# Head 0's inverted blocks: the store ahead of the next weight slot, and VectorE's use of their return behind two low parts

## The chip, the cores and the metric

One Trainium2 chip, all 8 cores. Each core computes the last 128 rows of its own window of the sequence, and the cores exchange nothing. The metric is the device time of the slowest core in microseconds (us). Before the change its median over three runs is 616.74 us.

## The reference, cut to what matters

```python
hn = rms_norm(x, norm_g)                        # (1024, 1024)
proj = hn @ w_in                                # all heads' columns
# 6 heads of gated delta rule; per head and chunk:
a_mat = where(strict, einsum('id,jd->ij', k*beta, k) * decay, 0)
t_mat = a_mat + eye                             # its inverse is wanted
u = triangular_solve(t_mat, v*beta);  w = triangular_solve(t_mat, k*beta*exp(gc))
# scan over the chunks: state, output
# 6 heads of mLSTM, and 4 heads of cross-attention:
probs = softmax(xq @ mem_k.T * HEAD_DIM**-0.5);  o_mem = (probs @ mem_v) * silu(x_z)
h = x + concat(o_gdn, h_mlstm, o_mem) @ w_out
out = rms_norm(h, final_norm_g)
```

## The kernel before

Weights pass through four slots of 1024 x 256 columns: SyncE's queue loads one (`w_raw`), ScalarE rounds it to a high part (`w_hi`), VectorE subtracts to get the low part (`w_lo`, four instructions for each slot), and TensorE multiplies in three terms. A slot is loaded again once TensorE is done with the slot four before it. Between the projections TensorE does the steps of the heads. For each delta-rule head the 16x16 diagonal blocks of `t_mat` are inverted by VectorE (`inverted`, 64 blocks at once, one to a partition); the result is stored to DRAM (`inverse`), loaded back with tokens on partitions (`by_rows`) and masked into place (`masked_back`). Head 0 does this while TensorE projects slots 6 to 8 (query columns of the cross-attention and of the delta rule); slot 9 holds the keys and values of head 1, which TensorE takes next. The softmax of the cross-attention (`x_most` on VectorE, then ScalarE) and the convolutions `query(0)` and `query(1)`, which wait for the last projection of slot 8, stand in the same stretch of VectorE's program.

Of the kernel before, what the change touches and what calls it, by code (L numbers as in the profile page):

```python
# [129 lines left out]
def last_unit(slot):  # L130

    if slot < FIRST_OUT:
        return max(i for i, u in enumerate(UNITS) if u[0] == slot) + 1
    return ALL_UNITS + slot - FIRST_OUT + 1
# [73 lines left out]
def plan(p):  # L208

    first, ends = phase_units(p)[0], ends_of(p)  # L210
    steps = STEPS if p + 1 < GH else STEPS[:STEPS.index("r0")]
    fill = FILL_LAST if p == GH - 1 else FILL if p else FILL_0
    share = ends[-1] / sum(fill.get(s, 0) for s in steps)
    out, done = {}, 0.0
    for s in STEPS:
        done = ends[-1] if s == "end" or s not in steps else min(ends[-1], done + share * fill.get(s, 0))
        ticks = int(done + 0.01)
        out[s] = (ticks, first + sum(e <= ticks for e in ends), first + sum(e < ticks for e in [0] + ends[:-1]))
    return out
# [20 lines left out]
def build(nc, x, live, away, mem, norm_g, w_in, conv_w, a_log, dt_bias, gdn_g, i_bias, f_bias, mlstm_g,  # L240
          mem_g, w_kv, w_out, final_g, out, cut, inverse):
    ctx = ExitStack()
    with ctx:
# [11 lines left out]
        def sem(name):  # L255
            return ctx.enter_context(nc.semaphore(name))
# [161 lines left out]
        S = {n: sem(n) for n in names}  # L418
# [72 lines left out]
        def _(sp):  # L491
# [77 lines left out]
            def loads(units):  # L569

                while nxt[0] < FIRST_OUT + RING and last_unit(nxt[0] - RING) <= units:
                    load(nxt[0])
                    nxt[0] += 1
# [3 lines left out]
            def cut_out(h):  # L577
                sp.wait_ge(S["g_cut"], h + 1)
                sp.dma_start(by_tokens(cut), by_rows[:, :, :]).then_inc(S["g_cut_out"], 16)
                sp.wait_ge(S["g_cut_out"], 16 * (h + 1))  # L580
                if h:
                    sp.wait_ge(S["g_att"], h)
                sp.dma_start(b_pairs[:, :, :], cut).then_inc(S["g_blocks"], 16)
# [2 lines left out]
            cut_out(0)  # L586
            for h in range(GH):
                cum = plan(h)
                loads(cum["d1"][1] if h else last_unit(5))
                sp.wait_ge(S["g_binv"], h + 1)  # L590
                sp.dma_start(inverse, b_inv[:, :, :]).then_inc(S["g_binv_out"], 16)
                sp.wait_ge(S["g_binv_out"], 16 * (h + 1))
                sp.dma_start(by_rows[:, :, :], by_tokens(inverse)).then_inc(S["g_back"], 16)
                loads(cum["s6"][1])
                if h + 1 < GH:
                    cut_out(h + 1)
# [433 lines left out]
        def _(dve):  # L1030
# [11 lines left out]
            def lo_quarters(upto, most=QUARTERS * len(SLOTS)):  # L1042

                upto = min(upto, quarters[0] + most)
                while quarters[0] < upto:
                    s, q = divmod(quarters[0], QUARTERS)
                    dve.wait_ge(w_hi_done, s + 1)
                    at = (slice(0, P), s % RING, slice(q * KT // QUARTERS, (q + 1) * KT // QUARTERS),
                          slice(0, GATES if SLOTS[s][0] == GATE else WCOLS))
                    low = w_hi[:, s, q * KT // QUARTERS:(q + 1) * KT // QUARTERS, GATES:2 * GATES] if SLOTS[s][0] == GATE else w_lo[at]  # L1050
                    ins = dve.tensor_tensor(low, w_raw[at], w_hi[at].bitcast(F32), ALU.subtract)  # L1051
                    if q == QUARTERS - 1:
                        ins.then_inc(w_split, 1)
                    quarters[0] += 1

            def split_lo(s):
                lo_quarters(QUARTERS * (s + 1))
# [128 lines left out]
            def m_tables():  # L1186

                dve.wait_ge(S["gate_m_tab"], 1)
                chain.done(dve.tensor_scalar(tab[:, GH:, T_X, :], tab[:, GH:, T_X, :], SCALE, None, ALU.mult))
                dve.wait_ge(S["gate_exp"], 3)  # L1190
                dve.tensor_copy(wacc[:, :], tab[:, GH:, T_L, OWN - 1])
                chain.done(dve.tensor_tensor(wend[:, :, :], tab[:, GH:, T_F, :], tab[:, GH:, T_X, :], ALU.mult))
                for c in range(OWN - 2, -1, -1):
                    dve.tensor_tensor(wend[:, :, c], wend[:, :, c], wacc[:, :], ALU.mult)
                    chain.done(dve.tensor_tensor(wacc[:, :], wacc[:, :], tab[:, GH:, T_L, c], ALU.mult))
                dve.sem_inc(S["tables"], 1)

            def x_most():

                dve.wait_ge(S["x_sc"], 2)  # L1200
                chain.done(dve.tensor_reduce(sm[:, 29, 0:XH], ps[:, 2:4, :].rearrange("p a (h m) -> p (a h) m", h=2),
                                             AX.X, ALU.max))
                dve.tensor_scalar(sm[:, 30, 0:XH], sm[:, 29, 0:XH], -SCALE, None, ALU.mult).then_inc(S["x_nb"], 1)
# [131 lines left out]
            def new_values(h):  # L1335
                for half in range(2):
                    c4 = slice(4 * half, 4 * half + 4)
                    dve.wait_ge(S["g_vt"], 2 * h + half + 1)
                    dve.tensor_tensor(vcs[h % 2][:, c4, :], ps[:, 4 + half, :].rearrange("p (c t) -> p c t", c=4),
                                      over(sm[:, 4, c4], P), ALU.mult).then_inc(S["g_nv"], 1)  # L1340

            def inverted(h):

                chain.done(dve.tensor_copy(b_inv[:, :, :], block_ident[:, :, :]))
                dve.wait_ge(S["g_blocks"], 16 * (h + 1))
                for k in range(BLOCK - 1):
                    below = BLOCK - 1 - k
                    row = b_inv[:, k, 0:k + 1].unsqueeze(1).broadcast_to([NC * BLOCKS, below, k + 1])
                    column = b_pairs[:, k, k + 1:BLOCK].unsqueeze(2).broadcast_to([NC * BLOCKS, below, k + 1])
                    step = block_step[:, 0:below * (k + 1)].rearrange("p (i j) -> p i j", i=below)  # L1350
                    chain.done(dve.scalar_tensor_tensor(out=step, in0=column, scalar=-1.0, in1=row,  # L1351
                                                        op0=ALU.mult, op1=ALU.mult))
                    target = b_inv[:, k + 1:BLOCK, 0:k + 1]
                    ins = dve.tensor_tensor(target, target, step, ALU.add)
                    if k < BLOCK - 2:
                        chain.done(ins)
                ins.then_inc(S["g_binv"], 1)
# [13 lines left out]
            def masked_back(h):  # L1371

                dve.wait_ge(S["g_back"], 16 * (h + 1))
                dve.tensor_tensor(minvs[h % 2][:, :, :].rearrange("p c (g j) -> p c g j", g=BLOCKS),
                                  by_rows[:, :, :].unsqueeze(2).broadcast_to([P, NC, BLOCKS, BLOCK]),
                                  block_mask[:, :, :].unsqueeze(1).broadcast_to([P, NC, BLOCKS, BLOCK]), ALU.mult)\
                    .then_inc(S["g_m"], 1)

            def blocks(h, cum):

                if h == 0:
                    split_lo(6)
                    new_values(0)
                    inverted(0)
                    split_lo(7)
                    m_tables()
                    split_lo(8)
                    masked_back(0)
                    x_most()
                    query(0)  # L1390
                    query(1)
                    split_lo(9)
                    x_divided()
                    next_keys(0)
                    spare(cum, "d1", "d2", 0)
                    return
                new_values(h)
                finish_b(h - 1)
                if h % 2 == 0:
                    query(h)  # L1400
                    query(h + 1)
                spare(cum, "vt", "d1", 4 * (h % 2))
                if h == GH - 1:
                    dve.wait_ge(S["x_silu"], 1)
                    ox_z = own[:, O_XZ:O_XZ + XW]
                    dve.tensor_tensor(ox_z, ox_z, own[:, O_XQ:O_XQ + XW], ALU.mult).then_inc(S["mixed"], 1)
                inverted(h)
                next_keys(h)
                spare(cum, "d1", "d2", 0)
                if h == GH - 1:  # L1410
                    split_lo(FIRST_OUT)
                masked_back(h)
# [51 lines left out]
            def gdn(h):  # L1464
                vc = vcs[h % 2]
                cum = plan(h)
                if h:
                    finish_a(h - 1)

                blocks(h, cum)  # L1470
                minv = minvs[h % 2]

# [612 lines left out]
```

## Time and profile before

| | |
|---|---|
| median of 3 runs | 616.74 us (615.26 to 616.84) |
| the profiled execution's own time | 615.19 us |
| its span on the slowest core, core 1 | 613.5 us |
| spans of cores 0 to 7 | 609.4, 613.5, 610.5, 607.2, 607.1, 610.6, 613.2, 609.6 us |
| granted TensorE clock, mean of core 1 | 0.968 (0.975 to 0.983 on the others) |
| busy on core 1: PE, DVE, ACT | 560.4, 390.3, 311.4 us |
| share of the last chain: PE, DVE, DMA | 72%, 13%, 5% |

PE is TensorE, DVE is VectorE, ACT is ScalarE, SPq is SyncE's DMA queue. A granted clock of 1.0 is 2.4 GHz. The profile shows one execution; "L1051" is line 1051 of the kernel. Times in a row are from the start of the span.

### The profile page before, as it was taken

The numbers are of one execution on the slowest core, as the hardware profiler recorded it, in microseconds if no ns is written. First come the engines' busy times: TensorE is split into PE (matmuls) and PEld (weight loads), VectorE is DVE, ScalarE is ACT, GpSimd is POOL, SyncE is SP. The second block draws the span as 40 slices with busy tenths as digits, with TensorE's granted clock in tenths as the row PEclk, the third lists the DMA queues.
The fourth block names the chain that finished last, engine by engine and source line by source line (L and its number), as shares of the span: only waits on it lengthen the run. The fifth ranks groups of instructions, "written<-read, shape, count | busy, mean of one in ns | idle before, by whom it ended". The sixth has DMA issues, their size and how long they took to land.

```text
span 613.5 us, 12342 instructions; the slowest of 8 cores (607.1 to 613.5 us)
## 1 busy us (share of the span) xinstructions
PE 560.4 (91%) x5075; PEld 507.4 (83%) x5075; DVE 390.3 (64%) x968; ACT 311.4 (51%) x645; POOL 45.9 (7%) x75
## 2 busy tenths in 40 slices
PE   7669989949999999999999999899999998998974
PEld 4457789938899888998889988799888998998863
DVE  5666598442835678536965566755689637766784
ACT  5647754314647345761636724366446555354641
POOL 6221000000000100100001010010100101000000
PEclk9669998969999999999999999999999999999998
DMA  7832044540330434300250042220333501324620
GB/s 177 264 117 70 1 146 137 140 145 1 106 103 1 138 82 129 85 2 1 82 143 1 3 138 78 78 71 2 115 101 74 143 2 36 114 76 135 208 72 34
DMA packets 75578, 54.43 MB, mean 89 GB/s; under 512 B 16561, under 2 KB 73728, under 8 KB 75522
## 3 DMA queue, kind: packets, MB, share of 16 engines
q1 hardware_dynamic: 75522, 53.64, 31.0%
q8 instruction: 40, 0.66, 0.5%
q14 instruction: 16, 0.13, 0.1%
HBM read 52.32 MB, written 1.31 MB: 87 GB/s over the span
## 4 chain that ended last, share of the span: by engine, by line
PE 72%; DVE 13%; DMA 5%; ACT 5%; issue 3%; SPq 2%; POOL 0%; DVEq 0%; POOLq 0%; ACTq 0%
PE ps L1589 28%; PE ps L1583 22%; DVE w_lo L1051 5%; PE ps L2028 2%; ACT w_hi L739 2%; PE ps L1740 2%; DMA x_in<-in_x 2%; PE ps L1604 1%; PE ps L2035 1%; DMA by_rows<-inverse 1%; PE ps L2008 1%; PE ps L1997 1%; PE ps L1888 1%; PE ps L2001 1%; DMA inverse<-b_inv 1%
## 5 line engine op out<-in xcount | busy, mean ns | idle before, releaser
L1589 PE MATMUL ps<-w_hi,xn_hi 128*128 128x256 f32 x512 | 151.7, 296 | 0.0
L1589 PE MATMUL ps<-w_lo,xn_hi 128*128 128x256 f32 x512 | 147.9, 289 | 0.0
L1589 PE MATMUL ps<-w_hi,xn_lo 128*128 128x256 f32 x512 | 147.7, 288 | 0.0
L1051 DVE TENSOR_TENSOR w_lo<-w_raw,w_hi 128x512 fp32r<-128x512 f32 x172 | 111.5, 684 | 10.0 <-ACT w_hi L739 9.5
L1583 PE MATMUL ps<-xn_hi,w_hi 128*128 128x512 f32 (+1 forms) x240 | 92.2, 384 | 14.2 <-DVE w_lo L1051 14.2
L1589 PEld LDWEIGHTS ps<-w_hi,xn_hi 128*128 128x128 f32 x512 | 97.4, 190 | 0.8 <-DVE w_lo L1051 0.3
L1589 PEld LDWEIGHTS ps<-w_hi,xn_lo 128*128 128x128 f32 x512 | 97.3, 190 | 0.6
L1589 PEld LDWEIGHTS ps<-w_lo,xn_hi 128*128 128x128 f32 x512 | 97.5, 190 | 0.2
L1583 PE MATMUL ps<-xn_lo,w_hi 128*128 128x512 f32 (+1 forms) x240 | 91.0, 379 | 0.0
L1583 PE MATMUL ps<-xn_hi,w_lo 128*128 128x512 f32 (+1 forms) x240 | 90.9, 379 | 0.0
L739 ACT ACTIVATE w_hi<-w_raw 128x2048 fp32r<-128x2048 f32 (+1 forms) x44 | 82.3, 1876 | 5.1 <-DMA w_raw<-in_w_out 4.7
L1583 PEld LDWEIGHTS ps<-xn_hi,w_hi 128*128 128x128 f32 x240 | 46.3, 193 | 22.4 <-DVE w_lo L1051 15.0
L1583 PEld LDWEIGHTS ps<-xn_hi,w_lo 128*128 128x128 f32 x240 | 46.2, 193 | 7.8
L1583 PEld LDWEIGHTS ps<-xn_lo,w_hi 128*128 128x128 f32 x240 | 46.3, 193 | 7.2
L1529 DVE TENSOR_SCALAR zed<-ps,sm 128x128 f32<-128x128 f32 x48 | 16.9, 351 | 51.6 <-PE ps L2028 51.6
L777 ACT ACTIVATE kend<-ps,wend 128x128 f32<-128x128 f32 x42 | 15.2, 362 | 53.0 <-PE ps L1589 53.0
L762 ACT ACTIVATE raw<-ps 128x512 f32<-128x512 f32 x24 | 14.3, 596 | 53.2 <-PE ps L1583 53.2
L1124 DVE SCALAR_TENSOR_TENSOR kc<-raw,params,kc 128x1024 f32<-128x1024 f32 x18 | 23.1, 1284 | 7.2 <-ACT kc L821 6.8
L1351 DVE SCALAR_TENSOR_TENSOR block_step<-b_pairs,b_inv 64x15 f32<-64x15 f32 (+7 forms) x90 | 17.8, 198 | 11.9 <-DMA b_pairs<-cut 8.9
L771 ACT ACTIVATE own<-ps 128x256 f32<-128x256 f32 x16 | 6.2, 384 | 35.5 <-PE ps L1589 35.5
L1526 DVE SCALAR_TENSOR_TENSOR rhs<-ps,tab,vc 128x128 f32<-128x128 f32 x42 | 14.6, 348 | 14.9 <-PE ps L2016 14.9
L2028 PE MATMUL ps<-rhs,minv_t 128*128 128x128 f32 x84 | 17.8, 293 | 6.9 <-DVE rhs L1526 6.7
(328 smaller groups left out, 1067.6 us busy)
## 6 DMA issues: line engine op xcount, KB each, us to landing
w_raw<-in_w_in SPq DMA_DIRECT2D x19, 1024.0 KB, 6.3
w_raw<-in_w_in SPq DMA_DIRECT2D x24, 512.0 KB, 5.3
x_in<-in_x SPq DMA_DIRECT2D x8, 512.0 KB, 6.2
w_raw<-in_w_mem_kv SPq DMA_DIRECT2D x4, 1024.0 KB, 7.7
w_raw<-in_w_out SPq DMA_DIRECT2D x8, 512.0 KB, 5.2
w_raw<-in_w_out SPq DMA_DIRECT2D x4, 640.0 KB, 4.9
x_in<-in_mem SPq DMA_DIRECT2D x2, 512.0 KB, 6.0
w_raw<-in_w_out SPq DMA_DIRECT2D x4, 256.0 KB, 4.9
```

Source lines behind the costliest of these rows:

```text
L739: act.activation(w_hi[:, s % RING, :, cols], w_raw[:, s % RING, :, cols], ACT.Copy).then_inc(w_hi_done, 1)
L762: act.activation(raw[:, b, LEAD + half * HALF:LEAD + (half + 1) * HALF], ps[:, bank, :], ACT.Copy)\
L777: act.activation(kend[:, part % 2, :], ps[:, bank, 0:P], ACT.Copy, scale=wend[:, n, part:part + 1])
L1051: ins = dve.tensor_tensor(low, w_raw[at], w_hi[at].bitcast(F32), ALU.subtract)
L1124: ins = dve.scalar_tensor_tensor(out=dst, in0=raw[:, b, FIRST + tap:FIRST + tap + SEQ], scalar=params[:, col:col + 1], in1=dst, op0=ALU.mu ...
L1351: chain.done(dve.scalar_tensor_tensor(out=step, in0=column, scalar=-1.0, in1=row, op0=ALU.mult, op1=ALU.mult))
L1526: dve.scalar_tensor_tensor(out=rhs[:, c % 2, :], in0=ps[:, 2, 0:P], scalar=tab[:, h, T_NE, c:c + 1], in1=vc[:, c, :], op0=ALU.mult, op1=AL ...
L1529: dve.tensor_scalar(zed[:, c % 2, :], ps[:, 3, 0:P], sm[:, late_row(h) if c < OWN else weight_row(h), c:c + 1], None, ALU.mult)\
L1583: return pe.matmul(dst, (wh, wh, wl)[term][:, k, :], (xh, xl, xh)[term][:, k, :], start=(j == 0), stop=(j == UNIT - 1))
L1589: return pe.matmul(dst, (xh, xh, xl)[term][:, k, :], (wh, wl, wh)[term][:, k, :], start=(j == 0), stop=(j == UNIT - 1))
L1740: mm = pe.matmul(ps[:, 4 + half, (c % 4) * P:(c % 4 + 1) * P], kc[:, c, :], kc[:, c, :], start=(c % 4 == 0), stop=(c % 4 == 3), skip_group ...
L2028: pe.matmul(ps[:, 3, 0:P], minv_t[:, c, :], vc[:, 0, :] if c == 0 else rhs[:, c % 2, :], start=True, stop=True).then_inc(S["g_y"], 1)
```

## The change

For head 0 alone, SyncE's queue holds slot 9 (`last_unit(5)`: slots up to 9) back until the store of the inverted blocks has been issued, and slots 10 and on until `by_rows` has returned. VectorE takes the low part of slot 9 directly behind that of slot 8, then `x_most()`, then `masked_back(0)` and the two `query` calls.

```diff
             for h in range(GH):
                 cum = plan(h)
-                loads(cum["d1"][1] if h else last_unit(5))
+                loads(cum["d1"][1] if h else last_unit(4))
                 sp.wait_ge(S["g_binv"], h + 1)
                 sp.dma_start(inverse, b_inv[:, :, :]).then_inc(S["g_binv_out"], 16)
+                if h == 0:
+                    loads(last_unit(5))
                 sp.wait_ge(S["g_binv_out"], 16 * (h + 1))
                 sp.dma_start(by_rows[:, :, :], by_tokens(inverse)).then_inc(S["g_back"], 16)
+                if h == 0:
+                    sp.wait_ge(S["g_back"], 16)
                 loads(cum["s6"][1])
...
                     m_tables()
                     split_lo(8)
+                    split_lo(9)
+                    x_most()
                     masked_back(0)
-                    x_most()
                     query(0)
                     query(1)
-                    split_lo(9)
                     x_divided()
```

## Rows read from the trace of the kernel before

**Rows 1.** Timeline, core 1, VectorE and ScalarE: start, us, engine, line, what [idle before].

```profile
111.71 2.50 DVE L1051 TENSOR_TENSOR w_lo<-w_raw,w_hi 128x512 fp32r<-128x512 f32 x4
123.09 1.23 DVE L1374 TENSOR_TENSOR odd<-by_rows,block_mask 128x1024 f32<-128x1024 f32 x1 [8.89 <-DMA by_rows<-inverse]
128.28 2.49 DVE L1051 TENSOR_TENSOR w_lo<-w_raw,w_hi 128x512 fp32r<-128x512 f32 x4
...
115.17 1.91 ACT L739 ACTIVATE w_hi<-w_raw 128x2048 fp32r<-128x2048 f32 x1 [0.33 <-DMA w_raw<-in_w_in]
```

**Rows 2.** TensorE's waits, 118 to 150 us, core 1, then core 0: total, times, longest.

```profile
PE ps L1583 <- DVE w_lo L1051: 8.4, 1, 8.4
...
PE ps L1583 <- DVE w_lo L1051: 5.6, 1, 5.6
```

**Rows 3.** The chain that ended last, core 1: start us, us, what.

```profile
130.83 5.97 PE ps L1583 x15
...
143.56 10.21 PE ps L1583 x45
```

## The prediction

> TensorE bounds this kernel, and in the stretch of the change it stands still for VectorE. On core 1 it has finished slot 8 at about 122.4 us and waits 8.4 us for the low part of slot 9; on core 0 it waits 5.6 us at the same place [rows 2]. ScalarE had the high part of slot 9 ready at 115.17 + 1.91 = 117.1 us, and VectorE had been free since 114.2, but it stood at the masking of the returned blocks for 8.89 us, then did the maximum and the two queries, and began the low part only at 128.28 [rows 1]. On core 0 the return was not what held it: the queries, which need TensorE's own last product of slot 8, stand ahead of the low part.
>
> With the change the low part of slot 9 runs at about 117.1 to 119.6 us, ahead of TensorE's need at 122.4, so the whole wait goes, 8.4 us on core 1 and 5.6 on core 0 [rows 1, 2]. The idle time also cost clock: right after it 15 products took 5.97 us, 0.40 each, while 45 of the same kind later took 10.21, 0.23 each [rows 3]; 15 x 0.17 is 2.6 us more. That makes 11.0 us on core 1 and about 8.2 on a core like core 0. Core 1 was 4.1 us longer than core 0, so the cores should end closer together and the slowest gains some 9.5 us.
>
> The maximum now comes before the masking, at about 119.6, so the softmax is ready for TensorE earlier. The store leaves when the inversion ends, not behind 1 MB of weights, and slots 10 and 11, held for the return, are not needed before slot 9's four units are done. I expect no new stop from either, and from there on TensorE sets the pace, so the gain should last to the end.
>
> The strongest way to a slower kernel: the return, now under slot 9's load, comes so late that slots 10 to 12 queue up behind it and TensorE stops for one of them and restarts at the lower clock, which would give about 620 us.
>
> I predict 607.2 us, with a range of 604.0 to 611.5. Faster by over 0.3%: 0.93; within 0.3%: 0.04; slower by over 0.3%: 0.03.

## The result, and the profile after

The changed kernel takes 608.44 us in the median (607.19 to 609.71), against 616.0 us for the kernel before in the same comparison: a ratio of 0.9878, interval 0.9849 to 0.9906, so 1.2% faster. A few executions of the kernels further down took 3 to 10% longer, with a lower granted clock on some cores, and the times and means given there leave them out. The profiled execution took 608.04 us; its slowest core is now core 7, with a span of 606.3 us, and core 1, from which the rows of before come, has 605.3 us.

VectorE and ScalarE around slot 9, core 1 after the change, against rows 1 (start us, us, engine, line, what, idle before it):

```profile
113.16 2.50 DVE L1055 TENSOR_TENSOR w_lo<-w_raw,w_hi 128x512 fp32r<-128x512 f32 x4
117.28 2.50 DVE L1055 TENSOR_TENSOR w_lo<-w_raw,w_hi 128x512 fp32r<-128x512 f32 x4 [1.62 <-ACT w_hi L743]
121.53 1.23 DVE L1205 TENSOR_REDUCE sm<-ps 128x4 f32<-128x1024 f32 x1 [1.75 <-PE ps L1794]
122.86 1.22 DVE L1378 TENSOR_TENSOR odd<-by_rows,block_mask 128x1024 f32<-128x1024 f32 x1
...
115.33 1.91 ACT L743 ACTIVATE w_hi<-w_raw 128x2048 fp32r<-128x2048 f32 x1 [0.27 <-DMA w_raw<-in_w_in]
123.92 0.28 ACT L771 ACTIVATE qraw<-ps 128x131 f32<-128x131 f32 x1 [4.32 <-PE ps L1587]
```

The low part of slot 9 starts at 117.28 instead of 128.28 us and now waits only for its high part. It is done at 119.78, ahead of TensorE's last product of slot 8 at 123.9. The masking (`odd`) comes at 122.86 and waits for nothing.

The DMA queue of core 1 after the change:

```profile
108.54 0.47 SPq L591 DMA_DIRECT2D inverse<-b_inv  x1
109.05 1.24 SPq L504 DMA_DIRECT2D w_raw<-in_w_in  x2
110.54 1.10 SPq L595 DMA_DIRECT2D by_rows<-inverse  x1
115.57 0.99 SPq L529 DMA_DIRECT2D w_raw<-in_w_in  x2
```

The queue does what the diff says: the return is in by 115.57, when the next slot goes out. Before the change it came at about 123.

One stretch can be cut out of every trace in the same way: from the start of ScalarE's copy of slot 8's last unit to that of slot 9's last unit. The windows view of it, core 1 before and then core 1 after (stretch, us, busy PE, PEld, DVE, ACT, POOL with counts, granted clock, DMA share, GB/s):

```profile
122.45:160.48 38.03, 29.65 (x258) 24.57 (x259) 18.34 (x33) 14.21 (x22) 0.00 (x0) 0.87 0.21 61
```

```profile
123.92:151.01 27.09, 27.09 (x258) 22.59 (x257) 13.68 (x27) 14.10 (x23) 0.00 (x0) 1.00 0.17 45
```

The same 258 matrix instructions took 38.03 us at a mean granted clock of 0.87, and take 27.09 at 1.00 without a gap. Core 0 before and after, where the return had never been late:

```profile
120.94:156.15 35.21, 29.62 (x258) 24.51 (x259) 15.92 (x30) 14.10 (x23) 0.00 (x0) 0.90 0.16 40
```

```profile
120.26:147.34 27.08, 27.08 (x258) 22.57 (x257) 13.67 (x27) 14.10 (x22) 0.00 (x0) 1.00 0.17 41
```

So core 1 gains 10.9 us in this stretch and core 0 gains 8.1. TensorE has no wait in it on any of the eight cores. In the chain that ended last, the restart of rows 3 is gone too. Core 1 after:

```profile
121.49 5.82 PE ps L1587 x35
127.31 0.87 PE ps L1920 x8
128.19 4.12 PE ps L1587 x18
```

These 35 products are the last 20 of slot 8 and the first 15 of slot 9 in one piece. In core 0's chain of before, the 20 alone took 2.40 us, so the 15 now take about 3.4 us, where they took 5.97.

### The profile page after: what moved, and what is told of

Read it like the earlier page. It is cut to its first block, busy times and chain, and to the rows that moved or that the text cites. A ratio compares the mean times of both kernels' runs of the same rounds, so it can differ in the third digit from the quotient of the medians.

```text
span 606.3 us, 12343 instructions; the slowest of 8 cores (601.4 to 606.3 us)
## 1 busy us (share of the span) xinstructions
PE 559.9 (92%) x5075; PEld 506.3 (84%) x5075; DVE 390.2 (64%) x968; ACT 311.1 (51%) x645; POOL 44.8 (7%) x75
## 4 chain that ended last, share of the span: by engine, by line
PE 67%; DVE 16%; ACT 5%; DMA 5%; issue 4%; SPq 2%; POOL 0%; DVEq 0%; POOLq 0%; ACTq 0%
PE ps L1593 26%; PE ps L1587 18%; DVE w_lo L1055 6%; ACT w_hi L743 2%; PE ps L2032 2%; PE ps L1744 2%; PE ps L1892 2%; DMA x_in<-in_x 2%; DVE block_step L1355 2%; DVE b_inv L1358 1%; PE ps L1608 1%; PE ps L2039 1%; DMA w_raw<-in_w_in 1%; DVE kc L1128 1%; DMA b_pairs<-cut 1%
## 5 line engine op out<-in xcount | busy, mean ns | idle before, releaser
L1542 DVE SCALAR_TENSOR_TENSOR state<-state,tab,ps 128x128 f32<-128x128 f32 x36 | 12.5, 348 | 18.1 <-PE ps L2039 17.9
```

The costliest lines, as they stand in the source:

```text
L1542: ins = dve.scalar_tensor_tensor(out=state[:, :], in0=state[:, :], scalar=tab[:, h, T_L, c:c + 1], in1=ps[:, 6, 0:P], op0=ALU.mult, op1=AL ...
```

## The experiments

The question is which of the two halves of the change made the gain, and what the stretch was made of. Theory A: the place of slot 9's low part in VectorE's program. Rival B: the order of the store, the loads and the return in SyncE's queue. All four kernels ran on one chip beside the kernel before (615.83 us, median of 19 runs). This table gives the stretch on each core, worked out by subtracting the start times of ScalarE's two copies in each trace:

| stretch in us, cores 0 to 7 | |
|---|---|
| before | 35.21, 38.03, 35.17, 34.95, 34.89, 35.18, 37.48, 34.49 |
| changed kernel | 27.08 to 27.09 on all eight |
| VectorE's order alone | 27.08 to 27.09 on all eight |
| queue alone | 34.81, 34.74, 35.03, 35.38, 34.94, 35.19, 34.73, 35.13 |
| low part ahead of the queries only | 28.89, 33.98, 28.90, 34.14, 28.90, 29.75, 28.89, 34.25 |
| TensorE's wait filled | 33.00, 33.00, 32.99, 33.01, 33.31, 33.00, 32.98, 34.00 |

### VectorE's order alone

```diff
                     split_lo(8)
+                    split_lo(9)
+                    x_most()
                     masked_back(0)
-                    x_most()
                     query(0)
                     query(1)
-                    split_lo(9)
```

> VectorE's new order with SyncE's queue as before the change. The stretch compared is from ScalarE's copy of slot 8's last unit to its copy of slot 9's last unit: 34.5 to 38.0 us on the eight cores before the change, 27.1 us on every core after it. Theory A (the place of slot 9's low part in VectorE's program is the cause): the stretch is 27.1 us on every core although the return of the inverted blocks may still come at about 123 us on some cores, and the time is that of the changed kernel, 607 to 610 us. Rival B (the order of the store and the loads is what counts): the late return still holds VectorE, the cores where it is late keep a stretch above 30 us, and the time is 612 us or more.

Measured: 607.46 us, ratio 0.986, interval 0.9831 to 0.9889, which overlaps that of the whole change. On its core 1 the return was as late as before:

```profile
116.55 2.50 DVE L1051 TENSOR_TENSOR w_lo<-w_raw,w_hi 128x512 fp32r<-128x512 f32 x4 [2.68 <-ACT w_hi L739]
119.73 1.22 DVE L1201 TENSOR_REDUCE sm<-ps 128x4 f32<-128x1024 f32 x1 [0.69 <-PE ps L1790]
120.99 0.17 DVE L1203 TENSOR_SCALAR sm<-sm 128x4 f32<-128x4 f32 x1
123.00 1.23 DVE L1374 TENSOR_TENSOR odd<-by_rows,block_mask 128x1024 f32<-128x1024 f32 x1 [1.83 <-DMA by_rows<-inverse]
```

```profile
122.13:149.22 27.09, 27.09 (x258) 22.59 (x257) 14.66 (x27) 14.10 (x23) 0.00 (x0) 1.00 0.31 89
```

The masking waited 1.83 us for a return at 123.0, and TensorE did not notice: its stretch is 27.09 us, with no wait in it. This is theory A's number, and B's "above 30 us on the cores where it is late" did not come.

### The queue alone

```diff
-                loads(cum["d1"][1] if h else last_unit(5))
+                loads(cum["d1"][1] if h else last_unit(4))
                 sp.wait_ge(S["g_binv"], h + 1)
                 sp.dma_start(inverse, b_inv[:, :, :]).then_inc(S["g_binv_out"], 16)
+                if h == 0:
+                    loads(last_unit(5))
...
+                if h == 0:
+                    sp.wait_ge(S["g_back"], 16)
```

> SyncE's queue as in the change, VectorE's order as before it. Theory A: the two queries, which need slot 8's last product, still stand ahead of slot 9's low part, so TensorE waits 5.6 us on every core and the stretch is about 35 us everywhere; only the 8.4 and 7.7 us of the two cores with a late return fall to 5.6, so the time is 611 to 616 us. Rival B: the stretch falls to 27 to 30 us and the time to 607 to 610 us.

Measured: 615.38 us, ratio 0.9991, interval 0.997 to 1.0012: no difference clear of the noise. Its slowest core, core 7, VectorE and then TensorE's waits from 118 to 150 us:

```profile
115.00 1.23 DVE L1378 TENSOR_TENSOR odd<-by_rows,block_mask 128x1024 f32<-128x1024 f32 x1 [1.69 <-DMA by_rows<-inverse]
...
121.94 0.28 DVE L1330 TENSOR_SCALAR qt<-qraw,params 128x128 f32<-128x128 f32 x1 [1.27 <-ACT qraw L771]
...
124.66 2.49 DVE L1055 TENSOR_TENSOR w_lo<-w_raw,w_hi 128x512 fp32r<-128x512 f32 x4
```

```profile
PE ps L1587 <- DVE w_lo L1055: 5.6, 1, 5.6
```

The masking is over at 116.2, long before TensorE is done with slot 8, and still the low part starts at 124.66, behind the two queries. The queries wait for ScalarE's copy of slot 8's last product, so from TensorE's last product it is always the copy, two queries (2.7 us) and four subtractions (2.5 us): 5.6 us, on every one of the eight cores. The queue change does shave the longest stretches (at most 35.4 us in this trace, where two cores of the kernel before had 38.0 and 37.5), but the time of the slowest core did not move measurably.

### The low part ahead of the queries only

```diff
                     masked_back(0)
                     x_most()
+                    split_lo(9)
                     query(0)
                     query(1)
-                    split_lo(9)
```

> As the kernel before, with slot 9's low part moved ahead of the two queries only: the masking of the returned blocks and the maximum still come first. The queue is as before the change. Theory A with its two parts: on cores where the return lands before about 117 us the stretch is 27.1 us; on cores where it lands at 122 to 123 us VectorE masks, takes the maximum and splits for 1.2 + 1.2 + 2.5 = 4.9 us after it, TensorE waits about 5 us, and the stretch is 32 to 35 us. The time is set by those cores if there are any, 609 to 613 us. If only the queries counted, the stretch would be 27.1 us on every core; if only the return counted, it would stay above 34 us everywhere.

Measured: 612.3 us, ratio 0.9953, interval 0.9934 to 0.9971, about two fifths of the whole change's gain. The traces show why it is a part only. VectorE's timeline on core 0, where the return was early, and then on core 7, where it was late:

```profile
114.31 1.23 DVE L1374 TENSOR_TENSOR odd<-by_rows,block_mask 128x1024 f32<-128x1024 f32 x1 [1.48 <-DMA by_rows<-inverse]
118.70 1.23 DVE L1201 TENSOR_REDUCE sm<-ps 128x4 f32<-128x1024 f32 x1 [3.16 <-PE ps L1790]
119.96 0.17 DVE L1203 TENSOR_SCALAR sm<-sm 128x4 f32<-128x4 f32 x1
120.04 2.49 DVE L1051 TENSOR_TENSOR w_lo<-w_raw,w_hi 128x512 fp32r<-128x512 f32 x4
```

```profile
121.36 1.22 DVE L1374 TENSOR_TENSOR odd<-by_rows,block_mask 128x1024 f32<-128x1024 f32 x1 [7.61 <-DMA by_rows<-inverse]
...
123.83 2.49 DVE L1051 TENSOR_TENSOR w_lo<-w_raw,w_hi 128x512 fp32r<-128x512 f32 x4
```

TensorE's wait in the stretch, core 0 and then core 7:

```profile
PE ps L1583 <- DVE w_lo L1051: 1.5, 1, 1.5
```

```profile
PE ps L1583 <- DVE w_lo L1051: 4.4, 1, 4.4
```

The late cores (1, 3 and 7) behaved as expected: TensorE waits 3.9 to 4.4 us, the stretch is 34.0 to 34.3. The four early cores missed the forecast of 27.1 us: they have 28.9, with a wait of 1.5 us. Core 5, whose return landed at 120.2 us, lies between: a wait of 2.3 us and 29.75. The piece left out of the forecast is the maximum: it waits for TensorE's attention scores (3.16 us idle on core 0), and the low part stood behind it. So three things held the low part back in the kernel before, one behind the other: the return, the scores and the queries. Each has to be passed, and the full order passes all three.

### TensorE's wait filled with idle products

```diff
                         if part == 0:
                             pe.wait_ge(w_split, s + 1)
# ahead of it:
+                        if part == 0 and s == len(BEFORE):
+                            for d in range(44):
+                                pe.matmul(ps[:, 4, 0:WCOLS], xn_hi[:, d % KT, 0:P], xn_lo[:, d % KT, 0:WCOLS],
+                                          start=True, stop=True)
```

> The kernel before with 44 more products of 256 columns on TensorE, whose result nobody reads, just ahead of its wait for slot 9's low part (44 x 0.12 = 5.3 us at the full clock, in a wait of 5.6 us). Theory of the clock (the stretch is 8 us longer than after the change for a wait of 5.6 us because the engine restarts at half clock): the granted clock stays at 1.0 through the stretch, which falls from about 35 to about 32.7 us on the cores with a wait of 5.6 us. Rival (the 2.5 us beyond the wait are other waits): the stretch stays at about 35 us. On a core with a wait of 8.4 us some 3 us of idle time are left, and its stretch should fall from 38.0 to about 35.5 us if that idle time costs no clock.

Measured: 611.13 us, ratio 0.9924, interval 0.9894 to 0.9955. Core 0:

```profile
120.81:153.81 33.00, 32.65 (x302) 27.90 (x301) 15.92 (x30) 14.11 (x22) 0.00 (x0) 1.00 0.14 33
```

VectorE does the same work here as in the kernel before (15.92 us busy in both), and the low part comes no earlier; only TensorE is kept busy until then. The granted clock stays at 1.00 where it was 0.90, and the stretch falls from 35.21 to 33.00. On six cores the stretch is 27.1 us of work and 5.9 us of unused products and waiting, without a restart. That leaves 2.2 us on core 0 for the lost clock. The part of the forecast for a core with a wait of 8.4 us was not put to the test: the latest return of this trace, on core 7 at 121.0 us, left 1.4 us idle, with a stretch of 34.00 and the clock at 1.00. The kernel gained more than the stretch: on the mean of the eight cores the stretch gained 2.5 us and what comes behind it 1.5. The second part was not expected, and is taken up below.

## Why the prediction was right, and where it was off

**TensorE waited for the low part of slot 9, and nothing else.** Right. The kernel is faster because VectorE now makes the low part of slot 9 before TensorE asks for it. The wait was 8.4 us on core 1 and 5.6 on core 0, and it is gone on every core. From ScalarE's copy of slot 8's last unit to that of slot 9's, the mean of the eight cores fell from 35.7 to 27.1 us. With VectorE's new order alone, and the queue as it was, this stretch is the same 27.1 us on all eight cores, and the kernel took 607.46 us; the whole change takes 608.44.

**The return is not what held the low part on core 0, and the new queue order brings no stop.** Right. Of the two halves of the change, only the order on VectorE matters. With the queue change alone the kernel took 615.38 us against 615.83, which is no difference clear of the noise, and TensorE still waited 5.6 us on all eight cores. The earlier return (115.6 instead of 123 us on core 1) is worth nothing once the low part stands ahead of it: with the order alone the masking waited until 123.0 us on core 1, and TensorE's stretch was the same 27.09 us. The slower outcome that the forecast feared, a return so late behind slot 9's load that the next slots' loads pile up, did not come: the return took 4.9 to 6.8 us from issue to landing, and from 122 to 215 us no core's TensorE waited for weights.

**The idle time also cost clock, 2.6 us.** Right in kind and size. On core 1 the stretch shrank by 38.03 - 27.09 = 10.94 us (forecast 11.0), on core 0 by 35.21 - 27.08 = 8.13 (forecast 8.2), for waits of 8.4 and 5.6 us. The profile before shows a mean granted clock of 0.87 and 0.90 in the stretch, part of it at 1.2 GHz and the rest at 2.4 GHz (on core 1 0.50 from 131 to 135 us and 1.00 from 137 to 139); after the change it is 1.00, which is 2.4 GHz throughout. With the wait left in place and filled with 44 unused products, the clock stayed at 1.00 and core 0's stretch fell from 35.21 to 33.00 us. Behind the wait of 8.4 us the first ten products of 512 columns started 0.43 us apart, later ones 0.23. The Trainium skill ("TensorE: Matmul & The Clock Gate", "Part 1: The HAM clock gate") says that the array's clock falls to half when the engine has been idle and rises after it has been busy, and gives start-to-start times of 0.427 us and 0.216 us for such products at the two clocks. By that rule the trace agrees in this stretch: the fall follows the wait. Elsewhere in these traces the length of the stop did not decide it, as the last section tells.

**The softmax gets earlier because the maximum moves ahead of the masking, at about 119.6 us.** Half missed. On core 1 the maximum came at 121.5, since it waits 1.75 us for TensorE's scores, and ScalarE's exponentials stand behind its copy of slot 8 at 123.9. They started 1.65 us earlier than before (124.10, not 125.75). On core 0, where the return had not been late, they stood directly behind that copy before and after. TensorE did not wait for them in either kernel. The same oversight spoilt a forecast of an experiment: with the low part ahead of the queries but behind the maximum, the cores with an early return were expected to lose their wait and kept 1.5 us of it.

**The slowest core gains about 9.5 us, and the gain lasts to the end.** This is the step whose size was off. The ratio gives 616.0 x 0.0122 = 7.5 us. The 9.5 lies between the 11.0 us of core 1 and the 8.2 of core 0, and no sum was given for it. The forecast of 607.2 us is closer to the measured 608.4 than the gain is, because it started from 616.74 us and the comparison had 616.0; that part is luck. The cores do end closer together, 601.4 to 606.3 us instead of 607.1 to 613.5. In the two profiled executions the mean span of the eight cores fell from 610.1 to 603.8 us, 6.4 us. The parts are: the stretch 8.6 us shorter (35.7 to 27.1 in the mean), the time ahead of it 0.9 us longer (121.6 to 122.5), and the time behind it 1.3 us longer (452.9 to 454.2). The time ahead lies almost wholly before the first changed instruction (at about 105 us), and moves as much from core to core: 119.9 to 122.9 us before, 120.3 to 124.6 after. In the time behind it two things grew, and by estimate they make up about the 1.3 us. One is a low part that comes late once more, in a later head: TensorE waited 0.9 us for it in the mean of the eight cores before and 1.55 after. The slowest core after the change shows it (TensorE's waits, 320 to 410 us, then VectorE):

```profile
PE ps L1587 <- DVE w_lo L1055: 2.3, 1, 2.3
```

```profile
367.69 0.17 DVE L1355 SCALAR_TENSOR_TENSOR block_step<-b_pairs,b_inv 64x15 f32<-64x15 f32 x1 [4.96 <-DMA b_pairs<-cut]
```

It is the same pattern: VectorE stands at a load from DRAM for 4.96 us, and a low part of TensorE's stands behind it. Before the change, core 0 had 3.21 us and core 1 4.23 us at that place, and TensorE waited 0.5 and 1.5 us. In the kernel with the filled wait it was 2.08 us on core 0, and TensorE did not wait for a low part there at all. Behind the stretch that kernel was 1.5 us shorter than the kernel before in the mean, which had not been expected, and this is where that lies, at least in part.

The other is the clock. Behind this wait core 0 of the changed kernel lost clock and core 4 did not (windows view, core 0 and then core 4, after waits of 2.2 and 2.0 us):

```profile
380.00:385.00 5.00, 5.00 (x93) 4.84 (x92) 1.95 (x4) 0.28 (x1) 0.00 (x0) 0.75 0.12 40
```

```profile
380.00:385.00 5.00, 5.00 (x103) 4.84 (x102) 2.87 (x6) 0.81 (x3) 0.00 (x0) 1.00 0.36 124
```

The slowest core, core 7, kept its clock there and lost it later, where core 5 kept it (core 7, then core 5):

```profile
552.00:555.00 3.00, 3.00 (x44) 2.62 (x42) 1.95 (x5) 0.63 (x3) 0.00 (x0) 0.50 0.00 0
```

```profile
552.00:555.00 3.00, 2.42 (x46) 2.14 (x46) 1.93 (x6) 0.38 (x4) 0.00 (x0) 1.00 0.15 25
```

An estimate from the busy time and the granted clock of windows of 4 us puts this loss, behind the stretch, at 0.9 us in the mean of the eight cores before and 1.7 after, between 0 and 3.4 us on single cores. Whether the change itself makes the load later and the clock fall more often, or whether both vary from execution to execution, was not tried. There is one trace of each kernel, and the time behind the stretch is 452.9 us before, 454.2 after, 454.1 with VectorE's order alone, 453.3 with the queue change alone, 452.4 with the low part ahead of the queries only and 451.4 with the wait filled. Over all runs the mean span of the cores was 610.4 us before (19 runs), 603.5 with the change (4) and 602.1 with VectorE's order alone (3), which is 6.9 and 8.3 us less. All four runs of the changed kernel fell short of the 8.6 us (6.5 to 7.7); of the order alone this cannot be said from three runs (7.4 to 9.5).

## What to carry to other kernels

VectorE took its operations in the order of its program: it stood 8.89 us at the masking although the low part's inputs were ready. So an operation whose inputs are ready is held by whatever stands ahead of it. Look for the low-cost operation that the bottleneck engine waits for, and list everything ahead of it that waits for something else (here a return from DRAM, the scores, and a copy of TensorE's own last product). If one of those waits for the bottleneck engine itself, no earlier transfer can help: the wait has a floor, here 5.6 us on every core with the queue change alone. Count a stall of TensorE at its length and what the restart costs, here another 1.8 to 3.0 us for stalls of 3.9 to 8.4 us, and compare all cores: the two slowest showed the return, and only the other six showed the queries.

## What the runs showed of the hardware that had not been expected

- The length of a stop alone did not tell whether it cost clock. With the low part ahead of the queries only, core 0 waited 1.5 us and core 5 waited 2.3 us, and their granted clock stayed at 1.00 over the stretch; core 7 waited 4.4 us and had 0.90, with 29.88 us busy for the work that otherwise takes 27.1. All stops of 3.9 us and more in this stretch cost clock. But in a later head of the changed kernel the clock was 0.75 from 380 to 385 us behind a stop of 2.2 us (core 0) and 1.00 behind one of 2.0 us (core 4), and core 7 ran at 0.50 from 552 to 558 us behind a wait of 1.1 us that core 5 had too, at 1.00. What made the difference was not tried.
- In the kernel before, cores 0 and 1 had a granted clock of 0.81 from 94 to 106 us, where core 2 had 1.00 with TensorE about as busy (11.87 and 11.79 us of 12). It ended ahead of the stretch of the change. No core of the other five traces shows it there. It is no part of the gain in the stretch, but it lies in the time ahead of it on core 1, the slowest.
- The load of 64 KB that brings the blocks back took 2.2 us from issue to landing on core 0 before the change and 7.7 us on core 1, with the next slots' loads issued 0.4 us behind it on both. With those held back and the load of slot 9 just ahead of it, it took 4.9 and 5.0 us on these two cores, and 6.7 to 6.8 us on cores 3 and 7. What made the difference between the two cores before the change was not tried.
- The stretch without a stop is the same on all eight cores within 0.01 us (27.08 to 27.09), in two kernels. All the spread of the kernel before in this place was waiting and restart.
